# A two-block transformer kernel: the second block handed from product to product by token tile

## What was changed

Each product of the second block is done one token tile at a time (`tile_pass`: both slabs for tile 0, then both for tile 1), so that four parted half slabs have to be held; the fourth buffer lies where the attention bias is loaded later. Norms, transposes and splits go by tile, and TensorE takes them up between the quarters of the other tile's pass. The feed-forward's first two slabs are multiplied with tokens as rows (`up_rows`) and the squares are transposed after that (`turn_squares`); its last two slabs of `w_down` run tile 0 whole, then tile 1. Values come ahead of keys and queries, tile 0's rows first. Loops over the feed-forward are unrolled. The output is stored in four pieces instead of two. The bias load waits until the fourth buffer is free.

```diff
+def buffer_of(c):
+    if c < C_A:
+        return c % NC
+    if c < C_BK:
+        return (3, 0, 1, 2)[(c - C_A) % 4]
+    return (c - C_BK) % NC if c < C_BM else (2, 0, 1, 3)[(c - C_BM) % 4]
...
+                if n == 1:
+
+                    wait_used(pool, C_BV)
                     pool.dma_start(bias[:, :, :], hankel(A["b_rel_bias_2"])).then_inc(bias_in, 16)
...
 # ScalarE, to the next product (VectorE has the same order)
+            def to_next(done, n, before, c0, scale, dst=hT):
+
+                next(done)
+                norm(n, 0, by_tile(before, 0))
+                split_to(c0)
+                turn_tile(f"nT{n}t0", 0, scale, dst)
+                split_to(c0 + 1)
+                next(done)
+                split_to(c0 + 2)
+                norm(n, 1, by_tile(before, 1))
+                turn_tile(f"nT{n}t1", 1, scale, dst)
+                split_to(c0 + 3)
...
 # TensorE
-            norm(2)
-            wait_drained(pe, "nT2a")
-            wait_drained(pe, "nT2b")
-            natural("v0", hT)
-            natural("v1", hT)
...
-            wait_drained(pe, "sv0")
-            wait_drained(pe, "sv1")
-            turn_rows(("pTa", "pTb"), U)
-            wait_drained(pe, "pTa")
-            wait_drained(pe, "pTb")
-            natural("am0", hT)
-            natural_by_tile("am1", hT)
...
+            def tile_pass(job, c0, t, act, last=False, between={}):
+
+                begin(job)
+                for q in range(4):
+                    c = c0 + q
+                    n, half = divmod(q, 2)
+                    pe.wait_ge(chunk_low, c + 1)
+                    for i in range(4):
+                        ins = mm3(bank(job, n), [a[:, 4 * half + i, t * P:(t + 1) * P] for a in act],
+                                  [part_of(c, j)[:, i, :] for j in range(2)],
+                                  start=half == 0 and i == 0, stop=half == 1 and i == 3)
+                    if last and q < 3:
+                        ins.then_inc(chunk_used, 1)
+                    if q in between:
+                        between[q]()
+                end(ins, job)
...
+            norm_tile(2, 0)
+            wait_drained(pe, "nT2t0")
+            tile_pass("vt0", C_V, 0, hT, between={1: lambda: norm_tile(2, 1)})
+            wait_drained(pe, "nT2t1")
+            tile_pass("vt1", C_V, 1, hT, last=True)
+            pe.wait_ge(x_ready, X_MIX + 2)
+            tile_pass("ut0", C_U, 0, hT)
+            pe.wait_ge(wsT_ready, 1)
+            spatial(0)
+            pe.wait_ge(x_ready, X_EXP)
+            tile_pass("ut1", C_U, 1, hT, last=True, between={0: lambda: spatial(1), 1: lambda: turn_gated(0)})
+            wait_drained(pe, "pTt0")
+            tile_pass("amt0", C_AM, 0, hT, between={1: lambda: turn_gated(1)})
+            wait_drained(pe, "pTt1")
+            tile_pass("amt1", C_AM, 1, hT, last=True, between={2: lambda: norm_tile(3, 0)})
...
+                def up_rows(j, half, t):
+
+                    c = c0 + 2 * j + half
+                    pe.wait_ge(chunk_low, c + 1)
+                    w = [part_of(c, i) for i in range(2)]
+                    for k in range(KD):
+                        ins = mm3(PS[:, 4 + 2 * j + t, half * S:(half + 1) * S], [a[:, k, t * P:(t + 1) * P] for a in hT],
+                                  [v[:, k, :] for v in w], start=k == 0, stop=k == KD - 1)
+                    if t == 1:
+                        ins.then_inc(chunk_used, 1)
+
+                def turn_squares(j):
+
+                    pe.wait_ge(sqr_ready, squares + j + 1)
+                    turn(f"up{layer}{j}", [sqr[:, t * NB + i * P:t * NB + (i + 1) * P] for i in range(4) for t in range(T)])
...
+                wait_drained(pe, f"nT{n}t0")
+                up_rows(0, 0, 0)
+                up_rows(0, 1, 0)
+                norm_tile(n, 1)
+                up_rows(1, 0, 0)
+                up_rows(1, 1, 0)
+                wait_drained(pe, f"nT{n}t1")
+                up_rows(0, 0, 1)
+                up_rows(0, 1, 1)
+                up_rows(1, 0, 1)
+                turn_squares(0)
+                up_rows(1, 1, 1)
...
+                for q in range(4):
+                    ins = down(6 + q // 2, q % 2, c0 + 28 + q, [0], False)
+                ins.then_inc(tile_full, 1)
+                for q in range(4):
+                    down(6 + q // 2, q % 2, c0 + 28 + q, [1])
+                    if q == 2 and then:
+                        then()
+
+            mlp(0, 3, lambda: norm_tile(4, 0))
+            pe.wait_ge(kv_low, 1)
+            tile_pass("bvr1", C_BV, 1, hR, between={1: lambda: norm_tile(4, 1)})
+            pe.wait_ge(kv_low, 2)
+            tile_pass("bvr0", C_BV, 0, hR, last=True)
             for j in ("bk0", "bk1"):
                 turned(j, hR)
...
+            tile_pass("bmt0", C_BM, 0, hT)
+            tile_pass("bmt1", C_BM, 1, hT, last=True, between={2: lambda: norm_tile(5, 0)})
+            mlp(1, 5)
```

More of the change, by code:

```diff
@@ L133 @@
 add_mlp_chunks(1)
+C_V, C_U, C_AM, C_BV, C_BK, C_BM = (CHUNK_OF[name] for name in ("v0", "u0", "am0", "bv0", "bk0", "bm0"))
+def buffer_of(c):
[4 more added lines that the diff above has]
+    return (c - C_BK) % NC if c < C_BM else (2, 0, 1, 3)[(c - C_BM) % 4]
+BUF = [buffer_of(c) for c in range(len(CHUNKS))]
+PREV = [max((d for d in range(c) if BUF[d] == BUF[c]), default=None) for c in range(len(CHUNKS))]
+FIRST_IN_A = {BUF[c]: c for c in range(C_A, C_A + 4)}
+FIRST_ON_BIAS = C_BM + 3
+USED, HALF_COUNT = {}, {}
+for _c, (_, _, _half, _job) in enumerate(CHUNKS):
+    if _job is None and _c < C_A:
+        HALF_COUNT[_c] = len(HALF_COUNT) + 1
+    elif _job is None:
+        USED[_c] = len(USED) + 1
 EXTRA = {0: R + 2, 1: R, 2: R + 3, 9: R + 2, 10: R, 11: R + 3}
@@ L411, in wait_used @@
                 wait_full(eng, job)
-            elif CHUNKS[c][2] == 1:
-                eng.wait_ge(slab_done, done_count(CHUNKS[c][0]))
+            elif c >= C_A:
+                eng.wait_ge(chunk_used, USED[c])
             else:
                 eng.wait_ge(half_done, HALF_COUNT[c])
[L418 to L421, removed]
         def high_count(job, b):
@@ L579, in _ @@
             for t in range(T):
-                sp.wait_ge(x_ready, X_AT + 2 * t + 2)
-                sp.dma_start(out[0, t * P:(t + 1) * P, :], x[:, t, :]).then_inc(out_written, 16)
-            sp.wait_ge(out_written, 32)
+                for half in range(2):
+                    cols = slice(half * NB, (half + 1) * NB)
+                    sp.wait_ge(x_ready, X_AT + 2 * t + half + 1)
+                    sp.dma_start(out[0, t * P:(t + 1) * P, cols], x[:, t, cols]).then_inc(out_written, 16)
+            sp.wait_ge(out_written, 64)
         @block.gpsimd
@@ L970, in _ @@
[L970 to L992, removed]
+            def turn_tile(job, t, scale=None, dst=hT):
+                wait_full(act, job)
+                cols = slice(t * P, (t + 1) * P)
+                for b in range(2):
+                    if scale is None:
+                        ins = act.activation(dst[0][:, 4 * b:4 * b + 4, cols], bank(job, b).rearrange("p (k s) -> p k s", k=4),
+                                             ACT.Copy)
+                    for kk in range(4 if scale is not None else 0):
+                        k = 4 * b + kk
+                        ins = act.activation(dst[0][:, k, cols], bank(job, b)[:, kk * P:(kk + 1) * P], ACT.Identity,
+                                             scale=scale[:, k:k + 1])
+                    ins.then_inc(high_out, 1)
@@ new lines, in gelu @@
+            def gelu(job, dst, t):
+                wait_full(act, job)
+                for n in range(2):
+                    act.activation(dst[:, t, n * NB:(n + 1) * NB], bank(job, n), ACT.Gelu_apprx_tanh)\
+                        .then_inc(psum_drained[pair(job)], 1)
+            split_to(C_V)
+            norm(2, 0)
+            split_to(C_V + 1)
+            turn_tile("nT2t0", 0, vcol[:, V_GA0:V_GA0 + 8])
+            norm(2, 1)
+            split_to(C_V + 2)
+            turn_tile("nT2t1", 1, vcol[:, V_GA0:V_GA0 + 8])
@@ new lines, in _ @@
+            split_to(C_V + 3)
+            gelu("vt0", V, 0)
+            split_to(C_U + 2)
+            gelu("vt1", V, 1)
+            act.wait_ge(ln_var, 1)
+            act.activation(small[:, 176:178], small[:, 172:174], ACT.Sqrt).then_inc(ln_std, 1)
+            split_to(C_U + 3)
+            gelu("ut0", U, 0)
+            split_to(C_AM + 1)
+            turn_tile("pTt0", 0)
+            split_to(C_AM + 2)
+            gelu("ut1", U, 1)
+            split_to(C_AM + 3)
+            turn_tile("pTt1", 1)
@@ new lines, in post_square, with post_root @@
+            def post_square(n, t, half, src):
+                i = 4 * n + 2 * t + half
+                if i:
+                    act.wait_ge(post_ssq, i)
+                act.activation(junk[:, 0:NB], src, ACT.Square,
+                               accum_out=small[:, 180 + 2 * t + half:181 + 2 * t + half]).then_inc(post_ssq, 1)
```

(256 more changed lines are left out.)

342 lines of the change are left out of this document (120 added, 222 removed), and 12 rows, old and new, of the table JOBS.

## What the kernel has to compute

```python
def second_block(x, ...):                       # D = 1024, 256 tokens
    # layer 0
    uv = gelu(rms(h, g[0]) @ w_in); u, v = split(uv)
    v = layer_norm(v); sv = w_masked @ v + b    # per 128-frame block and channel group
    m = (u * sv) @ w_out
    h = h + rms(m, g[1])
    f = square(relu(rms(h, g[2]) @ w_up)) @ w_down      # 1024 -> 4096 -> 1024
    h = h + rms(f, g[3])
    # layer 1
    k, v = rms(h, kv_g) @ w_k, rms(h, kv_g) @ w_v
    q = rms(h, g[0]) @ w_q
    m = band_attention(q, k, v, bias) @ w_o
    h = h + rms(m, g[1])
    f = square(relu(rms(h, g[2]) @ w_up)) @ w_down
    return h + rms(f, g[3])
```

## Baseline

| | |
|---|---|
| time, median of 3 (range) | 1925.39 us (1919.13 to 1927.56) |
| the profiled execution: time, span | 1928.72 us, 1926.9 us |
| busy: TensorE, VectorE, ScalarE | 1509.0, 611.0, 452.5 us |
| second block, first product to the end | 1289.2 to 1926.9 us |
| split of a half slab: ScalarE, VectorE | 1.9, 2.29 us |
| DMA in the MLP window 1410 to 1565 us | 53% busy |

### One profiled run, no edit

The page is one execution under the profiler, slowest core; times in us unless marked ns, Lnnn a source line. Parts: engine busy times, 40 slices in busy tenths (PEclk is TensorE's granted clock), DMA queues, the critical chain, the costliest instruction groups (busy, mean ns, idle before and its releaser), DMA issues.

```text
span 1926.9 us, 20777 instructions
## 1 busy us (share of the span) xinstructions
PE 1509.0 (78%) x8769; PEld 957.7 (50%) x8769; DVE 611.0 (32%) x728; ACT 452.5 (23%) x597; POOL 97.8 (5%) x88
## 2 busy tenths in 40 slices
PE   4968799876777666776666766669899979779998
PEld 2866577431222212222212222137689969569987
DVE  2475755300000000000000000036454554755554
ACT  3443452200000000000000000034444453543443
POOL 1553200000000000000000000000000000000000
PEclk7987899887777878778888878779899989989999
DMA  9522487899999999999999999976245525314550
GB/s 339 157 88 87 175 284 305 344 427 428 429 428 429 428 429 428 428 429 429 429 428 429 429 429 428 428 306 220 98 175 189 196 94 205 123 44 175 190 196 29
DMA packets 97579, 565.17 MB, mean 293 GB/s; under 512 B 4748, under 2 KB 6040, under 8 KB 72952
## 3 DMA queue, kind: packets, MB, share of 16 engines
q1 hardware_dynamic: 94792, 555.81, 71.6%
q0 software_dynamic: 2112, 7.06, 1.2%
q10 hardware_dynamic: 624, 1.57, 0.2%
HBM read 563.37 MB, written 1.05 MB: 293 GB/s over the span
## 4 chain that ended last, share of the span: by engine, by line
PE 46%; DMA 42%; DVE 7%; ACT 3%; issue 2%; POOL 0%; SPq 0%; DVEq 0%; ACTq 0%; POOLq 0%
DMA ring_b<-in_w_exp_down_dram 19%; DMA ring_b<-in_w_exp_up_dram 19%; PE PS L1819 11%; PE PS L1820 11%; PE PS L1821 11%; PE PS L2124 3%; PE PS L2148 2%; PE PS L1802 2%; DMA ring_a<-in_a_w_in_dram 1%; DMA ring_a<-in_w_exp_up_dram 1%; PE PS L1890 1%; DMA arena<-in_ada_w_dram 1%; PE PS L1952 1%; DVE arena L1254 1%; ACT junk L739 1%
## 5 line engine op out<-in xcount | busy, mean ns | idle before, releaser
L2124 PE MATMUL PS<-ring_a,arena 128*32 128x512 f32 x1232 | 180.0, 715 | 106.0 <-DMA ring_a<-in_w_exp_up_dram 62.7
L2124 PE MATMUL PS<-ring_b,arena 128*32 128x512 f32 x768 | 130.8, 816 | 95.9 <-DMA ring_b<-in_w_exp_up_dram 63.1
L1819 PE MATMUL PS<-hT,parts 128*128 128x256 f32 x672 | 193.6, 288 | 12.0 <-POOL hT L609 9.8
L1820 PE MATMUL PS<-hT,parts 128*128 128x256 f32 x672 | 192.8, 287 | 0.0
L1821 PE MATMUL PS<-hT,parts 128*128 128x256 f32 x672 | 192.7, 287 | 0.0
L1548 DVE TENSOR_TENSOR arena<-PS,arena 128x512 f32<-128x512 f32 x16 | 11.1, 692 | 561.4 <-PE PS L2124 561.4
L1137 DVE TENSOR_TENSOR parts<-ring_a,parts 128x2048 fp32r<-128x2048 f32 (+1 forms) x62 | 141.7, 2292 | 99.2 <-ACT parts L721 98.9
L1668 DVE TENSOR_TENSOR parts<-ring_a,parts 128x2048 fp32r<-128x2048 f32 x60 | 137.4, 2292 | 107.2 <-ACT parts L1029 106.4
L2124 PEld LDWEIGHTS PS<-ring_a,arena 128*32 128x32 f32 x1232 | 36.5, 120 | 242.9 <-DMA ring_a<-in_w_exp_up_dram 103.9
L721 ACT ACTIVATE parts<-ring_a 128x2048 fp32r<-128x2048 f32 (+1 forms) x62 | 116.6, 1892 | 132.8 <-PE PS L1821 111.8
L944 ACT ACTIVATE arena<-PS 128x512 f32<-128x512 f32 x16 | 9.6, 597 | 564.1 <-PE PS L2124 564.1
(11 more groups left out here) (296 smaller groups left out, 1922.3 us busy)
## 6 DMA issues: line engine op xcount, KB each, us to landing
ring_a<-in_w_exp_gate_dram SPq DMA_DIRECT2D x45, 2048.0 KB, 25.6
ring_b<-in_w_exp_down_dram SPq DMA_DIRECT2D x45, 2048.0 KB, 26.0
ring_a<-in_w_exp_up_dram SPq DMA_DIRECT2D x32, 2048.0 KB, 25.6
ring_b<-in_w_exp_up_dram SPq DMA_DIRECT2D x32, 2048.0 KB, 26.5
ring_a<-in_w_exp_down_dram SPq DMA_DIRECT2D x16, 2048.0 KB, 26.4
ring_b<-in_w_exp_gate_dram SPq DMA_DIRECT2D x16, 2048.0 KB, 23.5
ring_a<-in_w_up_dram SPq DMA_DIRECT2D x16, 2048.0 KB, 8.4
ring_a<-in_w_down_dram SPq DMA_DIRECT2D x16, 2048.0 KB, 7.8
```

Source lines behind the costliest of these rows:

```text
L1819: mm(out, left[0], right[0], start=start, stop=False)
L1820: mm(out, left[0], right[1], start=False, stop=False)
L2124: ins = mm(PS[32 * j:32 * j + 32, side, :], xe[:, 2 * q + kk, :], w[:, kk, j * NB:(j + 1) * NB], start=q == 0 and kk == 0, stop=q == 3 and ...
```

## Forecast, written ahead of the run

TensorE was taken as the second block's limit. Gains of 11, 9, 9, 7, 4, about 3 and under 1 us, less about 1 us for queries ahead of the scores, summed to about 42 us: 1884 us, range 1866 to 1902.

## Timing with the edit

Change in run time: -1.1%.

The kernel after takes 1903.43 us (median of 5; 1900.38 to 1907.63) against 1925.39 us before: ratio 0.9891, 95% interval 0.9866 to 0.9916, that is 22 us less. The forecast was 1884 us, 42 us less, with 1902 us as the upper end. The profiled execution after took 1900.48 us, its span is 1898.7 us.

A forecast was written before the change was run, and what follows sets the result against it.

The forecast's parts named there:

- the three boundaries: Into keys and values and both feed-forwards: the first was to give back 11 us, the feed-forward entries 9 us each.
- the block's entry: Entry to the second block: the change was to give 4 us of its 6.4 us wait.
- the gating: Gating stretch of the second block, with 4.7 us idle and a clock of 0.89: to give about 7 us.
- entry, gating and clock: Three terms in the second block: entry 4 us, gating stretch about 7 us, clock that no longer falls about 3 us.
- three boundaries of about 20 us: Second block before the change: each boundary leaves TensorE idle or transposing for about 20 us, at a clock of 0.69 to 0.74.
- the clock: TensorE's clock in the second block: no longer falling, it was to give about 3 us.
- the waits that are left: At each boundary after the change: 7 us, as tile 1's steps with two 2.29 us splits queued need some 12 us.
- a slower kernel: VectorE's queue keeps each boundary as long, added transposes and drains cost about 7 us: 1932 us; slower by over 0.5%: chance 0.03.

## Looking back

### Why the prediction was wrong

A boundary is here the place where a product is normed, transposed and split for the next one: into both feed-forwards and into the values.

**The main cause of the outcome.** The change gained 22 us because TensorE now goes on with half slabs of tile 0 while tile 1 is normed: with TensorE held at the three boundaries until both tiles are through, all else as after, the kernel took 1924.4 us, as long as before (ratio 0.9995, 0.9983 to 1.0008). It gained no more for three reasons. A boundary had only 14.6 us without a product. Splits of weights in VectorE's and ScalarE's queues leave 4 to 7 us of waits at each: with the splits that stand there cut to 64 columns the kernel took 1882.9 us against 1903.4. And at the block's entry, the norm ahead of the second block's first product, one late split took back what the gating gave: with it queued earlier the kernel took 1896.2 us.

The forecast was 42 us; the traces of the second block differ by 25.1. Two steps of the sum account for the shortfall: the three boundaries, put at 29 us, gave 20.2, and entry, gating and clock, put at 14 us, gave 3.7.

**The first step that failed: the size of a boundary.** The prediction counted three boundaries of about 20 us as time in which TensorE idles or transposes, and of it hoped for 29 us. But the 20 us ran from the end of tile 0, and the kernel before already worked under that: tile 1's last 5.7 us of product lay inside. The row of the second of them said so: of 20.20 us TensorE was busy for 9.34, and only 3.69 of these were the transposes. With tile 0's norm held back until both tiles were through, the kernel before became 14 us slower (11 to 20), and its waits at the three boundaries grew by 16.5 us: about that much too much was in the sum. What would be left after the change was not put too low. The stretches without a product in the three stages, in order of time, are 10.7, 5.3 and 10.9 us in the kernel after, where the forecast left 11, 9 and 11; before they were 15.7, 14.6 and 15.7 us (with 1.1 us in each feed-forward behind its first slab), where the forecast took 20. That the shortfall is 9 us and not 16 owes most to the values, where 5.3 us are left instead of 9; that was luck, since the sum put the same waits at all three.

**The second step that failed: the block's entry, the gating and the clock.** They were put at 4, 7 and 3 us; the stages up to the end of the gated product gave 3.7 us. The entry's 4 us were taken from a wait of 6.4 us that stands at the first feed-forward and was counted there already; the entry's own waits fell from 10.7 to 8.9 us, and its stage became 3.4 us shorter since 8 of the 16 transposes moved behind the first product's start. That 3.4 is near 4 is luck. The gating did what was foreseen: its 4.7 us of idle time became none. But the fourth half slab was queued for its split behind the steps on tile 1's transposed rows, and TensorE takes up those transposes only after two quarters of tile 0's pass, the first of which runs at a clock of 0.51. TensorE then stood for 3.6 us and went on at 0.62, and the gated product took 81.2 us where it had taken 81.5. With these two queue entries exchanged it took 75.9 us and the kernel 1896.2. With that the entry and the gated product would have given 9.1 of the 14 us; which of the three terms the other 5 us were too much in, no run shows.

**What was right: the waits that are left.** Estimated at 7 us a boundary, they are 6.8, 4.2 and 6.3 us, and for the reason given: splits, on VectorE 2.29 us each, stand in the queues among tile 1's steps. At the first feed-forward tile 1's rows are ready 9.2 us after the product's end, without those splits 6.1 us, which two half slabs of tile 0, some 6 us, just cover; over the three boundaries 4.9 us of waits are left then, of 17.3. The Trainium skill, PSUM — Partial Sum Buffer, Engine vs sequencer instructions, states that the queues of ScalarE and VectorE are strictly first in, first out; the trace agrees: ahead of the values tile 1's first step on VectorE had its input at 1559.77 us and starts at 1560.72 us, where a split of 2.29 us ends.

**The other side.** The prediction gave a small chance to a slower kernel, if VectorE's queue with the splits in it kept each boundary as long as before. That did not come about, but the same mechanism is behind 12.4 of the 17.3 us of waits that remained.

### What to carry to other kernels

Before counting a boundary as recoverable, subtract TensorE's busy time in the window from its length and ask which instructions that busy time is: a boundary that is partly overlapped already looks just as long in the chain of waits. When work is handed over in smaller pieces, the engines that prepare the pieces run in queue order, so look at what stands between two steps of the chain that the next piece waits for: a preparation that could have come earlier holds that chain up (here tile 1's rows were ready 9.2 us after the product with the splits among its steps, and 6.1 us without). And an entry of such a queue that waits for a transpose which TensorE does only in the middle of its own work belongs behind the entries that don't wait for it.

### What the runs showed that was not expected

After the wait of 3.6 us at the entry TensorE's next 12 matmuls of 512 columns, granted 0.62 of the clock over their stretch, took 4.5 us, where the 12 ahead of the wait, at the full clock, took 3.0: the wait of 3.6 us cost 1.5 us more behind it. They started 0.43 us apart at first, which is 512 columns at the lower level of the clock (1.2 GHz), and 0.23 us apart at the end, at the upper one (2.4 GHz). And 256 columns of turned rows cost VectorE 3.37 us in 8 instructions before, while two tiles of 128 columns cost 2.15 us each in 8 instructions, so that handing over by tile made this step 0.9 us dearer.
